# Minimum distances, in steps of the attention loop, between small operations that follow each other on different engines

### What is the reference?

```python
def _mixer_layer(x, ln_w, w_in, q_norm, k_norm, w_f, b_f, w_out):
    h = _rmsnorm(x, ln_w)
    proj = jnp.einsum("bsd,de->bse", h, w_in)          # D = 1024 -> 2304
    q, k, v, g_a, u_f, g_f = jnp.split(proj, SPLITS, axis=-1)
    q = _apply_rope(_rmsnorm(q.reshape(B, S, N_Q_HEADS, HEAD_DIM), q_norm), cos, sin)
    k = _apply_rope(_rmsnorm(k.reshape(B, S, N_KV_HEADS, HEAD_DIM), k_norm), cos, sin)
    y_attn = _block_attention(q, k, v) * jax.nn.silu(g_a)     # 8 query heads, 2 KV heads, full softmax
    y_four = _fourier_mix(u_f, w_f, b_f) * jax.nn.silu(g_f)   # 2-D FFT, real part, 4 groups of 128
    y = jnp.concatenate([y_attn, y_four], axis=-1)
    return x + jnp.einsum("bse,ed->bsd", y, w_out)
# then a final RMSNorm
```

### What does the change do?

A table AFTER names, for five kinds of items, the item that each follows and the least number of attention steps between the two: 2 from the last part of a gate projection to its tanh, 2 from the tanh to `eg`, 3 from `qq` to `qn` and from `kq` to `kn`, and 2 from `os` to `of`. In the loop that spreads a window over its steps, an item of these kinds is put at the later of its old step and that distance. Nothing else moves; the work, the banks and the buffers are the same. It acts only between items of one window.

```diff
@@ -285,6 +285,17 @@
 SLOTS = (0, 2, 4)
+AFTER = {
+    "tg": lambda x: [(x[1:], 2)],
+    "eg": lambda x: [(("tg",) + x[1:], 2)],
+    "qn": lambda x: [(("qq", x[1]), 3)],
+    "kn": lambda x: [(("kq", x[1]), 3)],
+    "of": lambda x: [(("os", x[1]), 2)],
+}
@@ -333,9 +344,13 @@
         c, span = 0.0, hi - lo - 6
-        at = {}
+        at, done = {}, {}
         for x in m:
-            at.setdefault(lo + 3 + int(c / tot * span), []).append(x)
+            now = lo + 3 + int(c / tot * span)
+            if x[0] in AFTER:
+                now = max([now] + [done[k] + n for k, n in AFTER[x[0]](x) if k in done])
+            done[x[:-1] if x[0] in PARTS else x] = now
+            at.setdefault(now, []).append(x)
             c += cost(x)
         bg.append(at)
```

### Where does the old version spend its time?

How to read it: one execution, slowest core, us unless ns; L and a number is a source line. 1 busy time by engine, 2 the same in 40 slices (tenths; PEclk the granted TensorE clock), 3 DMA queues, 4 the chain that set the end, 5 groups by cost and what they waited for, 6 DMA issues and landing times.

```text
span 2608.9 us, 83114 instructions; the slowest of 8 cores (2597.7 to 2608.9 us)
## 1 busy us (share of the span) xinstructions
PE 2280.6 (87%) x30224; PEld 1214.0 (47%) x30224; DVE 1151.9 (44%) x2872; ACT 2113.1 (81%) x2337; POOL 641.8 (25%) x1065
## 2 busy tenths in 40 slices
PE   4977789988998889888998898989989898989887
PEld 3544444444444445444444444444444444444443
DVE  3754466556655665556555642213122222222212
ACT  3556677777787778777777779999999999999996
POOL 2771243223322332233323330101010101101000
PEclk7988899999999999999999999999999999999998
DMA  9934122222112111221122211010100101010100
GB/s 273 296 114 136 58 78 71 78 70 70 62 62 77 64 62 61 79 78 61 47 78 80 70 38 35 18 35 19 34 27 27 38 16 44 10 43 10 42 2 34
DMA packets 81573, 169.44 MB, mean 65 GB/s; under 512 B 15776, under 2 KB 36000, under 8 KB 81184
## 3 DMA queue, kind: packets, MB, share of 16 engines
q1 hardware_dynamic: 81184, 164.12, 19.2%
HBM read 120.04 MB, written 44.04 MB: 63 GB/s over the span
## 4 chain that ended last, share of the span: by engine, by line
PE 53%; ACT 22%; issue 9%; DVE 8%; POOL 3%; DMA 2%; SPq 1%; ACTq 1%; DVEq 0%; POOLq 0%
ACT arena L812 22%; PE psum L652 18%; PE psum L626 18%; PE psum L797 5%; PE psum L760 3%; PE psum L735 2%; PE psum L702 2%; DVE arena L1022 2%; PE psum L749 2%; PE psum L710 1%; PE psum L677 1%; DVE arena L1004 1%; PE psum L770 1%; DMA hts<-arena 1%; PE psum L779 1%
## 5 line engine op out<-in xcount | busy, mean ns | idle before, releaser
L812 ACT ACTIVATE arena<-psum 128x1024 bf16<-128x1024 f32 x2048 | 1982.0, 1047 | 227.8 <-PE psum L626 181.2
L626 PE MATMUL psum<-arena 64*128 64x256 bf16 x8192 | 836.2, 282 | 201.0 <-ACT arena L812 194.2
L652 PE MATMUL psum<-arena 128*128 128x65 bf16 x16384 | 899.1, 198 | 1.1 <-ACT arena L812 0.7
L652 PEld LDWEIGHTS psum<-arena 128*128 128x128 bf16 x16384 | 644.2, 100 | 460.8 <-issue 460.4
L626 PEld LDWEIGHTS psum<-arena 64*128 64x128 bf16 x8192 | 259.0, 94 | 694.8 <-issue 674.9
L797 PE MATMUL psum<-arena 128*128 128x512 bf16 x768 | 248.3, 384 | 14.9 <-DVE arena L981 11.0
L1022 DVE COPY arena<-psum 128x512 f32<-128x512 f32 x96 | 66.0, 688 | 314.2 <-PE psum L760 243.0
L847 ACT ACTIVATE arena<-arena 128x512 f32<-128x512 f32 x96 | 60.4, 629 | 155.7 <-DVE arena L1022 155.7
L1068 DVE TENSOR_TENSOR arena<-psum,arena 128x512 f32<-128x512 f32 x96 | 66.2, 690 | 231.5 <-PE psum L797 231.5
L1129 POOL TENSOR_SCALAR arena<-arena 128x1 f32<-128x1 f32 x96 | 20.3, 211 | 596.6 <-DVE arena L916 556.0
L864 DVE RECIPROCAL arena<-psum 128x4 f32<-128x4 f32 x96 | 17.4, 181 | 288.1 <-PE psum L652 288.0
(11 more groups left out here) (88 smaller groups left out, 2278.3 us busy)
## 6 DMA issues: line engine op xcount, KB each, us to landing
arena<-xs SPq DMA_DIRECT2D x80, 512.0 KB, 3.6
arena<-xp SPq DMA_DIRECT2D x64, 512.0 KB, 4.5
yp<-arena SPq DMA_DIRECT2D x32, 512.0 KB, 2.6
hts<-arena SPq DMA_DIRECT2D x48, 256.0 KB, 4.6
arena<-hts SPq DMA_DIRECT2D x24, 512.0 KB, 3.7
arena<-w_in SPq DMA_DIRECT2D x32, 256.0 KB, 7.6
yo<-arena SPq DMA_DIRECT2D x16, 512.0 KB, 2.6
arena<-mt SPq DMA_DIRECT2D x24, 256.0 KB, 4.2
```

The lines of the kernel that those rows point to most:

```text
L626: ins = e.matmul(bank(b)[:, o:o + 256], kT[jb][64 * ab:64 * ab + 64, kt * 128:(kt + 1) * 128], qT[C % 2][64 * ab:64 * ab + 64, hp, :], sta ...
L652: ins = e.matmul(acc(H, t, ab), pT[i % 3][:, o:o + 128], vx[jb][:, kt, ab, :], start=(kt == 0 and t == 0 and ab == 0), stop=(kt == nkt(C) ...
L812: e.activation(pT[i % 3][:, 0:512 * len(g)], bank(S_BASE[i % 2], len(g)), AF.Exp, scale=0.125).then_inc(S["ex"], 1)
```

### How fast was the old version?

| | before |
|---|---|
| median of 3 runs | 2612.92 us |
| the profiled execution | 2610.44 us, span 2608.9 us |
| TensorE (PE) busy | 2280.6 us, 87% |
| ScalarE (ACT) busy | 2113.1 us, 81% |
| VectorE (DVE) busy | 1151.9 us, 44% |
| GpSimd (POOL) busy | 641.8 us, 25% |

### What did the forecast say?

TensorE was taken to bound the first 16 windows and ScalarE the last 8. Savings of 70 and 22 us, together 92, gave 2613 - 92 = 2521 us, rounded to 2520, with a range of 2478 to 2572.

### Did it help?

Faster: a run takes 3.6% less time than it did.

The kernel is faster: the ratio to the kernel before is 0.9643, with a 95% interval of 0.9621 to 0.9665. That is 2519.7 us where it was 2613.0. The profiled execution took 2517.44 us, its slowest core 2515.9 us. Since the operations are the same, every microsecond has to be found in waits or in how long the same operation takes.

What follows compares the result with a forecast made beforehand.

Steps and rivals of the forecast that it cites:

- The cause: A tanh in its projection's step stalls in-order ScalarE and the next exponential: 83.2 us between 600 and 1600 us.
- The other distances: Those of `qn`, `kn` and `of` spare VectorE some waits for GpSimd; worth little, as VectorE is not the bound.
- The early stage: First 16 windows, bounded by TensorE: 60% of 116.5 us of waiting for the exponential recovered, 70 us.
- The late stage: Last 8 windows, bounded by ScalarE: 80% of ScalarE's own 27.7 us wait recovered, 22 us.
- With two steps between: Between projection and tanh, two exponentials run and VectorE's copy should be long done; no separate size given.
- The way to the other side: TensorE waits for its two background banks more than now for the exponential: about 2635 us; chance of slower 0.03.

### Why was the prediction right?

The forecast was 2520 us in a range of 2478 to 2572; by the ratio the kernel takes 2519.7 us. The cause was the forecast one. That the total came out within 1 us is luck: both stages were counted from the wrong stretch, and two terms of opposite sign were missing.

- *The cause: a tanh placed in the step of its projection holds up ScalarE, which works in order, and the exponentials behind it.* Right, and the main cause of the result. With the tanh's distance alone the kernel took 2521.1 us (ratio 0.9661, interval 0.9623 to 0.9698), as with the full change (0.9643); with every distance but the tanh's, 2609.5 and 2611.5 us beside 2609.1 to 2614.8 before. ScalarE's idle time ahead of the tanh went from 155.7 to 62.5 us.
- *The other distances (to the reader of the tanh, and between VectorE items with a GpSimd item between) are worth little.* Right by the same two runs. They touch engines with slack: VectorE is 44% busy and GpSimd 25%.
- *The early stage, bounded by TensorE, gives 70 us: 60% of the 116.5 us that TensorE waits for the exponential.* Windows 2 to 16 (steps 64 to 1024) gave 65.2 us. The 116.5 was too large: it took off the whole kernel's 194.2 us only the waits from 1750 us on (77.7), but the late stage begins at 1576.3 us and holds 93.2 of them; before it lie 101.0 us, 95.9 of them in windows 2 to 16. There the wait fell to 40.4 us, by 58%, so the share was right and the wait gave 55.5 us, not 70. What was left out: the same 30224 matmuls ran in less time, since the granted clock rose (0.96 to 0.98 in this stage, 18.8 us less busy; 30.3 us less over the whole kernel), and 9.5 us came back as TensorE's wait for a PSUM bank ahead of the output projection. 55.5 + 18.8 - 9.5 = 64.8.
- *The late stage, bounded by ScalarE, gives 22 us, 80% of ScalarE's own wait.* It gave 23.9 us, but not that way. The 27.7 us that were counted begin at 1750 us; over the whole stage ScalarE's wait ahead of the tanh was 34.0 us and fell to 14.2, by 58% and not 80%. That is 19.8 us; ScalarE also waited 2.6 us less for scores and was busy 1.5 us less. The too short stretch and the too high share cancelled.
- *"With two steps between, two exponentials run in that time and the copy should be long done."* This step missed. In the early windows ScalarE still idled 0.6, 1.3 and 0.4 us ahead of three of its four tanhs (1.7, 2.6 and 2.9 before). The scores are issued two steps ahead of the rest of a step, so ScalarE has already used most of a distance of two when the gate's last matmul runs, and VectorE's copy comes late on top: in the gate that was read closely the last matmuls started at 920.57 us, the copy at 922.03, the tanh at 922.85, and only one exponential ran between. With a distance of four ScalarE's wait was 12.1 us in all and the ratio to before 0.9525 (0.9501 to 0.9548), some 31 us below this change.
- *The way to the other side: waits for the two background banks outgrow the one that is removed.* They grew by 9.6 us (idle ahead of the output projection 14.9 to 24.5), a tenth of the gain. With the distance of four the wait for VectorE's bank copy grew further, from 20.5 to 33.9 us, against 18.8 us less waiting for the exponential in the early stage, so there it had become the largest of TensorE's waits.

The clock term was tested by leaving one gate a window, the second ga, in its old place. Beside the full change this added 16.7 us of waiting for the exponential in the early stage and 18.4 us of busy time for the same matmuls, with the granted clock down from 0.98 to 0.96 there; the kernel took 2562.48 us, about 43 us more than with the full change. The clock here has two levels, 1.2 and 2.4 GHz. From the mean clock of the profiled core (0.953 before, 0.970 after), TensorE stood at the lower level (1 - 0.953) x 2 x 2608.9 = 245 us before and (1 - 0.970) x 2 x 2515.9 = 151 us after. The Trainium skill, page "TensorE: Matmul & The Clock Gate", section "Terms", puts the loss at that time multiplied by one minus the clock's ratio, which would give an estimate of 94 x 0.5 = 47 us; the trace shows 30.3 us less busy time, and the measurement decides. Part of the distance comes from comparing two cores: on core 3 in both traces (0.957 and 0.970, so 224 and 151 us at the lower level) the same estimate is 36 us, beside 30.4 us less busy time (2280.7 to 2250.3). TensorE is busy for 88% of that core's span before, so some of the time at the lower level probably falls where it is idle anyway; that was not measured.

What stays open is why the clock went slightly the other way when only the gates gf, which stand at the start of a window, were moved: the mean fell to 0.949 and 0.950 on the two dies (0.953 and 0.958 before), TensorE's busy time rose by 9.2 us in the early stage, and of the 17.9 us of waiting removed there only 8.5 became time. By the trace's record the clock fell to its lower level 26 to 29 times on a core in that stage, where it had been 15 to 21 times before. With the gates ga alone moved, the median span of a core fell by 57.9 us, with gf alone by 17.7, with both by 91.9. Of the 16 us between, some 12 lie in the late stage, where the waits ahead of the tanh add up but TensorE's busy time does not: it was 910.87 us before, 916.81 with ga alone, 913.60 with gf alone, and 902.82 with both. Why the clock takes both kinds of gates there is open.

### What carries over to other kernels?

When one ordered list feeds engines that work in order, an item that reads another engine's result needs a distance in that list, and by these runs the distance should exceed the lead with which its own engine is fed: here scores run two steps ahead, two steps saved 93 us and four saved 124 (three were not tried). Put the distance first where the waiting engine feeds the bound one; the same distances on engines with slack changed nothing. Count a TensorE gap at more than its length when its removal lifts the granted clock (which gap does so had to be found by trying), take off what the next wait gives back, and look for that next wait (here a bank copy behind a VectorE item that waits for GpSimd).

### What did the runs show of the hardware?

- Shortening TensorE's gaps, with not one matmul changed, cut its busy time from 2280.6 to 2250.3 us, as the clock rose; a third of the gain. The longest waits for the exponential in windows 2 to 16 were 2.6 us before and 1.4 us after.
- The clock is not a plain sum over gaps. With the one long gap near a window's end put back (2.5 us in place of 1.3), the mean clock of the early stage went from 0.98 to 0.96; with the gap of a gf gate kept and the ga gates moved it stayed at 0.98; with the gf gap gone and the ga gaps kept it was 0.95, below the 0.96 of the kernel before. Nor does the longest gap alone decide: with four steps to the tanh TensorE waited up to 2.7 us for a bank, about once a window, and the mean clock of the early stage was 0.98 all the same.
